# Two hybrid layers, mixer stage: PSUM banks of the fills and the levels, and the order on TensorE, ScalarE, VectorE and GpSimd

### Which function is being tuned?

```python
h = rms_norm(x, attn_pre_g) * (1.0 + scale1) + shift1
proj = h @ w_in
# y_a: index scores pick the top 128 keys per query, softmax over them, values
# y_b: retention, decay exp(|i - j| * log_g) within a chunk of 64, a state between chunks
# y_c: gated linear attention
    log_a = log_sigmoid(a_low @ w_a2 + b_a) / GLA_TAU
    b = cumsum(log_a, axis=1)                       # in a chunk of 64
    decay = exp(-abs(b[:, :, None] - b[:, None, :]))
    A = einsum("bthk,btshk,bshk->bhts", qc, decay, kc)
    intra = einsum("bhts,bshd->bthd", A, vc)
    inter = einsum("bthk,bhkd->bthd", qc * exp(b), S)
    S = exp(b_last) * S + einsum("bshk,bshd->bhkd", kc * exp(b_last - b), vc)
# y_d: differential attention, softmax of two score sets, w = p0 - lam * p1
y = concatenate([y_a, y_b, y_c, y_d]) @ w_out
x = x + gate1 * rms_norm(y, attn_post_g)
h = rms_norm(x, mlp_pre_g) * (1.0 + scale2) + shift2
y = square(relu(h @ mlp_w1)) @ mlp_w2
```

### What does the change do?

Five things change, in both layers' mixers.

- **Fill banks.** From the 12th tile on (`THREE = 11`) the fills rotate through banks 4, 5 and 7. A tile that goes into a bank for the first time waits for the copy of the last turned probabilities, which used these banks.
- **Places of the fills.** In attention and before the gated levels the steps stand at other points of PE's order; 18 steps that stood in the level loop stand ahead of it. The keys are turned through bank 0 under signals of their own, and their copy is a function, `gla_keys_act`.
- **Levels.** The pairs use two bank pairs in rotation (banks 0 to 3), so that a pair waits for the copy of the pair before the last. Two steps stand behind a level, and two behind a tile's values. DVE's products for the next tile stand behind level 2 of this one, and its distances at the tile's end.
- **Exponentials.** In attention ACT takes the exponentials of tile 2 in turn with four copies of turned tiles, and those of tile 3 ahead of a fill copy.
- **Output and norm.** The last output part is in bank 0. The turns of norm 2 for tiles 0 and 1 stand between output products, and ACT, DVE and POOL take the norm steps of the tiles in a matching order.

```diff
--- before.py
+++ after.py
@@ -2932,8 +2932,10 @@
...
+        THREE = 11
+
         def fill_bank(n):
-            return 6 + n % 2 if n < BOTH else 7
+            return 6 + n % 2 if n < BOTH else 7 if n < THREE else (4, 5, 7)[(n - THREE) % 3]
...
@@ -2951,6 +2953,8 @@
...
                     pe_.wait_ge(f_ev.sem, f_ev.at(fill_before(n) + 1))
+                elif n >= THREE:
+                    pe_.wait_ge(turn.copied.sem, probs_turned["a", NT - 1])
                 out = PS[:, fill_bank(n), 0:fill_cols(n)]
...
@@ -3198,11 +3202,11 @@
...
-        def attend_scores_pe(i):
+        def attend_scores_pe(i, heads=range(4)):
             s = (i + 1) * P
...
                 pe_.wait_ge(ix_relu.sem, ix_relu.at(3 * IH))
-            for h in range(4):
+            for h in heads:
                 if i >= 1:
...
@@ -3321,7 +3325,7 @@
...
         gA = pT[:, 1, :, :]
-        kd_turned = [0]
+        keys_turned, keys_copied = sig("keys_turned"), sig("keys_copied")
         UNITS = 2 * (LEVELS + 1)
...
@@ -3340,17 +3344,23 @@
...
         def gla_keys_pe():
+            pe_.wait_ge(rt_ev.sem, rt_ev.at(len(RET)))
             pe_.wait_ge(g_dec.sem, g_dec.at(2))
-            turn.pe([(kd[:, i * P:(i + 1) * P], slice(i * P, (i + 1) * P)) for i in range(NT)])
-            kd_turned[0] = turn.turned.n
+            for i in range(NT):
+                mm = pe_.transpose(PS[:, 0, i * P:(i + 1) * P], kd[:, i * P:(i + 1) * P], ident)
+            mm.then_inc(keys_turned.sem, keys_turned.up())
+
+        def gla_keys_act():
+            act_.wait_ge(pv_mm.sem, pv_mm.at(4))
+            act_.wait_ge(keys_turned.sem, keys_turned.at(1))
+            act_.activation(PT[:, 0:512], PS[:, 0, :], ACT.Copy).then_inc(keys_copied.sem, keys_copied.up())
...
         def gla_states_pe():
-            pe_.wait_ge(turn.copied.sem, kd_turned[0])
-            pe_.wait_ge(rt_ev.sem, rt_ev.at(len(RET)))
+            pe_.wait_ge(keys_copied.sem, keys_copied.at(1))
             for c in range(7):
...
@@ -3363,8 +3373,8 @@
...
                 n = UNITS * i + 2 * lev + pair
-                if n >= 3:
-                    pe_.wait_ge(ga_ev.sem, ga_ev.at(n - 2))
+                if n >= 2:
+                    pe_.wait_ge(ga_ev.sem, ga_ev.at(n - 1))
                 for h in (2 * pair, 2 * pair + 1):
...
@@ -3372,7 +3382,7 @@
...
                         a_, b_ = levels_of(i)[hp, o:o + P], levels_of(i)[hp, LEVELS * P + o:LEVELS * P + o + P]
-                    mm = pe_.matmul(PS[:, 2 * (n % 3) + h % 2, 0:P], a_, b_, start=True, stop=True, tile_position=(32 * h, 0))
+                    mm = pe_.matmul(PS[:, 2 * (n % 2) + h % 2, 0:P], a_, b_, start=True, stop=True, tile_position=(32 * h, 0))
                 mm.then_inc(ga_mm.sem, ga_mm.up())
...
@@ -3433,15 +3443,12 @@
...
             if i >= 1:
-                products_dve(i)
-                if i + 1 < NT:
-                    distances_dve(i + 1)
                 dve_.wait_ge(pv_mm.sem, pv_mm.at(8 + i))
...
                     dve_.wait_ge(ga_mm.sem, ga_mm.at(n + 1))
-                    bank = PS[:, 2 * (n % 3):2 * (n % 3) + 2, 0:P]
+                    bank = PS[:, 2 * (n % 2):2 * (n % 2) + 2, 0:P]
                     dst = gA[:, 2 * pair:2 * pair + 2, :]
...
@@ -3450,12 +3457,16 @@
...
                         dve_.copy_predicated(dst, m, bank).then_inc(ga_ev.sem, ga_ev.up())
+                if lev == 2 and i + 1 < NT:
+                    products_dve(i + 1)
             dve_.wait_ge(intra_mm.sem, intra_mm.at(i + 1))
...
             dve_.tensor_tensor(y, y, PS[:, 0:4, 0:64], ALU.add).then_inc(pv_ev.sem, pv_ev.up())
+            if i + 2 < NT:
+                distances_dve(i + 2)
...
@@ -3789,6 +3800,9 @@
...
+        def part_bank(n):
+            return 0 if n == len(PARTS) - 1 else 7
+
...
@@ -3797,10 +3811,12 @@
...
             for n, (t, half) in enumerate(PARTS):
-                if n:
+                if part_bank(n) == 0:
+                    pe_.wait_ge(df_exp.sem, df_exp.at(2 * (4 * NT - 1)))
+                elif n:
                     pe_.wait_ge(part_ev.sem, part_ev.at(n))
                 for k in range(4):
-                    mm = product(PS[:, 7, :], hT[:, k, t * P:(t + 1) * P], w[:, k, half * 512:(half + 1) * 512], start=k == 0, stop=k == 3)
+                    mm = product(PS[:, part_bank(n), :], hT[:, k, t * P:(t + 1) * P], w[:, k, half * 512:(half + 1) * 512], start=k == 0, stop=k == 3)
                     if k == 3:
...
@@ -4018,9 +4034,11 @@
...
             attend_scores_pe(0)
-            fill_to(52)
+            fill_to(48)
+            for h, upto in enumerate((49, 50, 52, 54)):
+                attend_scores_pe(1, (h,))
+                fill_to(upto)
             mark("probs0")
-            attend_scores_pe(1)
             attend_probs_pe(0)
...
@@ -4035,9 +4053,11 @@
...
                 fill(1)
+            fill_to(70)
             mark("probs2")
             attend_probs_pe(2)
-            fill_to(71)
+            fill_to(72)
+            mark("values2")
             attend_values_pe(2)
...
@@ -4055,24 +4075,31 @@
...
             mark("low")
+            fill_to(114)
             low_turn_pe()
-            fill_to(116)
+            fill_to(117)
             low_pe()
-            fill_to(126)
+            fill_to(124)
+            mark("decay")
+            fill_to(131)
             mark("keys")
             gla_keys_pe()
-            fill_to(128)
+            fill_to(133)
+            gla_states_pe()
+            fill_to(146)
             mark("states")
-            gla_states_pe()
             for i in range(NT):
...
                     gla_level_pe(i, lev)
-                    fill(3)
+                    fill(2)
                 mark(("gla", i))
                 gla_values_pe(i)
+                if i + 1 < NT:
+                    fill(2)
             fill_to(8 * len(FILL))
...
             pe_.wait_ge(ga_ev.sem, ga_ev.at(UNITS * NT))
+            pe_.wait_ge(f_ev.sem, f_ev.at(len(FILL) - 1))
             for b in range(4):
...
@@ -4087,7 +4114,7 @@
...
                     diff_scores_pe(n)
-                part(3, ("probs", i))
+                part(3 if i + 1 < NT else 5, ("probs", i))
                 diff_probs_pe(i)
...
@@ -4104,17 +4131,19 @@
...
             out_rest_pe(w, 0, (0, 1))
-            out_rest_pe(w, 1, (0, 1))
             for k in (6, 7):
                 y_turn_pe(k)
-            out_rest_pe(w, 2, (0, 1))
+            out_rest_pe(w, 1, (0, 1))
             pe_.wait_ge(yturn.copied.sem, yturn.turned.n)
-            for t in range(3):
+            for t in range(2):
                 out_rest_pe(w, t, (2, 3))
+            out_rest_pe(w, 2, (0, 1, 2, 3))
+            norm2.pe(0)
             out_begin_pe(3)
-            out_rest_pe(w, 3, (0, 1, 2, 3))
-            for t in range(3):
-                norm2.pe(t)
+            out_rest_pe(w, 3, (0, 1))
+            norm2.pe(1)
+            out_rest_pe(w, 3, (2, 3))
+            norm2.pe(2)
...
@@ -4169,30 +4198,36 @@
...
             fill_act("probs0")
-            for i in range(NT):
-                for h in range(4):
-                    attend_exp_act(i, h)
-                probs_act(i, pv_mm.at(i) if i else 0)
-                fill_act(f"values{i}" if i < 2 else f"probs{i}")
-                if i < 2:
-                    fill_act(f"probs{i + 1}" if i == 0 else "values1")
-                if i == 1:
-                    for b in range(4):
-                        turn_act(TB[:, 8 + b, :])
-                    fill_act("probs2")
-                if i == 2:
-                    fill_act("probs3")
+            for h in range(4):
+                attend_exp_act(0, h)
+            probs_act(0, 0)
+            fill_act("values0")
+            fill_act("probs1")
+            for h in range(4):
+                attend_exp_act(1, h)
+            probs_act(1, pv_mm.at(1))
+            fill_act("values1")
+            for b in range(4):
+                turn_act(TB[:, 8 + b, :])
+                attend_exp_act(2, b)
+            fill_act("probs2")
+            probs_act(2, pv_mm.at(2))
+            fill_act("values2")
+            for h in range(4):
+                attend_exp_act(3, h)
+            fill_act("probs3")
+            probs_act(3, pv_mm.at(3))
             silu_act(B_G, 8)
...
             low_act()
+            fill_act("decay")
+            gla_exp_act()
+            gla_levels_act(0)
             fill_act("keys")
-            gla_exp_act()
-            act_.wait_ge(pv_mm.sem, pv_mm.at(4))
-            turn_act(PT[:, 0:512])
+            gla_keys_act()
+            gla_levels_act(1)
             fill_act("states")
-            gla_levels_act(0)
-            gla_levels_act(1)
             for i in range(NT):
...
@@ -4219,12 +4254,13 @@
...
                 back1.squares(t)
+            for t in range(2):
                 norm2.squares(t, back1.added, back1.added.at(t + 1))
...
             norm2.squares(2, back1.added, back1.added.at(3))
+            norm2.low_act(1)
```

(4 more changed lines are left out.)

12 lines of the change are left out of this document (8 added, 4 removed).

### Where does the old version spend its time?

The page is one execution under the profiler, slowest core; times in us unless marked ns, Lnnn a source line. Parts: engine busy times, 40 slices in busy tenths (PEclk is TensorE's granted clock), DMA queues, the critical chain, the costliest instruction groups (busy, mean ns, idle before and its releaser), DMA issues.

```text
span 3068.7 us, 40575 instructions
## 1 busy us (share of the span) xinstructions
PE 2763.3 (90%) x16483; PEld 1790.0 (58%) x16483; DVE 1329.3 (43%) x2725; ACT 675.8 (22%) x1537; POOL 245.3 (8%) x369
## 2 busy tenths in 40 slices
PE   6998888899798888779888999999999888899998
PEld 3545787464333333334445468888744555588887
DVE  3643455452111111256543567754457435423343
ACT  2134232111111111122311433310122204333100
POOL 0000000001111111112010011100021100100000
PEclk9999899999899999889999999999999889999999
DMA  6104444167999998651101136532211010122320
GB/s 227 55 28 166 139 167 153 40 261 308 419 389 396 417 396 361 250 216 56 42 14 55 37 119 217 206 129 83 97 64 42 28 56 28 55 83 83 109 104 28
DMA packets 146814, 469.88 MB, mean 153 GB/s; under 512 B 15389, under 2 KB 28731, under 8 KB 120519
## 3 DMA queue, kind: packets, MB, share of 16 engines
q1 hardware_dynamic: 126468, 416.19, 35.7%
q0 software_dynamic: 18912, 50.36, 4.4%
q10 hardware_dynamic: 1251, 0.77, 0.1%
HBM read 460.90 MB, written 26.28 MB: 159 GB/s over the span
## 4 chain that ended last, share of the span: by engine, by line
PE 44%; DVE 8%; ACT 2%; issue 1%; POOL 0%; DVEq 0%; ACTq 0%; POOLq 0%
PE ps_l L2655 37%; PE ps_l L3173 2%; DVE pT_notsel_l L3150 1%; DVE small_l L3148 1%; PE ps_l L76 1%; PE ps_l L3375 1%; DVE pT_notsel_l L3140 1%; DVE small_l L3492 0%; PE ps_l L3255 0%; PE ps_l L159 0%; DVE pT_notsel_l L2898 0%; ACT work_l L3236 0%; PE ps_l L3827 0%; DVE x L2900 0%; ACT arena_l L2990 0%
## 5 line engine op out<-in xcount | busy, mean ns | idle before, releaser
L2148 PE MATMUL ps_m<-w_m,gatheredT_m 128*64 128x512 f32 (+1 forms) x816 | 308.5, 647 | 52.7 <-issue 50.0
L2655 PE MATMUL ps_l<-ring_l,hT_l 128*128 128x256 f32 (+3 forms) x960 | 323.6, 484 | 7.6 <-ACT arena_l L2990 7.3
L2655 PE MATMUL ps_l<-early,hT_l 128*128 128x512 f32 (+1 forms) x576 | 268.9, 604 | 18.7 <-ACT arena_l L3823 9.6
L2655 PEld LDWEIGHTS ps_l<-ring_l,hT_l 128*128 128x128 f32 x960 | 183.1, 198 | 120.1 <-issue 88.8
L2148 PEld LDWEIGHTS ps_m<-w_m,gatheredT_m 128*64 128x64 f32 (+1 forms) x816 | 108.4, 165 | 188.1 <-issue 185.8
L2655 PE MATMUL ps_l<-hT_l,ring_l 128*128 128x256 f32 (+1 forms) x704 | 183.8, 410 | 3.1 <-ACT gla_l L2992 1.4
L2266 DVE TENSOR_TENSOR silu_m<-silu_m,ps_m 128x256 f32<-128x256 f32 x42 | 17.7, 421 | 365.1 <-ACT silu_m L2218 365.0
L2655 PEld LDWEIGHTS ps_l<-early,hT_l 128*128 128x128 f32 x576 | 105.9, 197 | 119.5 <-issue 91.3
L369 PE MATMUL ps_a<-arena_a,ring_a 128*128 128x512 f32 (+2 forms) x496 | 169.8, 519 | 0.9 <-DVE arena_a L516 0.9
L2655 PE MATMUL ps_l<-ring_l,arena_l 128*128 128x256 f32 x768 | 169.1, 379 | 0.7 <-ACT arena_l L168 0.7
L2655 PEld LDWEIGHTS ps_l<-ring_l,arena_l 128*128 128x128 f32 x768 | 145.8, 190 | 21.4 <-ACT arena_l L168 1.6
(11 more groups left out here) (620 smaller groups left out, 4306.9 us busy)
## 6 DMA issues: line engine op xcount, KB each, us to landing
w_m<-in_exp_w_gate SPq DMA_DIRECT2D x51, 1024.0 KB
w_m<-in_exp_w_up SPq DMA_DIRECT2D x51, 1024.0 KB
w_m<-in_exp_w_down SPq DMA_DIRECT2D x51, 1024.0 KB, 12.0
ring_l<-in_mlp_w SPq DMA_DIRECT2D x22, 2048.0 KB, 8.2
ring_a<-in_mod_w SPq DMA_DIRECT2D x12, 2048.0 KB, 9.0
pT_notsel_l<-in_mod_w POOLq DMA_DIRECT2D x24, 1024.0 KB, 5.6
early<-in_mlp_w SPq DMA_DIRECT2D x10, 2048.0 KB, 8.3
ring_a<-in_w_mod SPq DMA_DIRECT2D x9, 2048.0 KB, 9.1
```

Of the source, the lines that this page charges most:

```text
L2148: mm = pe_.matmul(PS[h * rows:(h + 1) * rows, 2, :], hg[s % 2][:, k, h * rows:(h + 1) * rows], gu_w[w][:, k, :, :], start=k == 0, stop=k = ...
L2655: mm = pe_.matmul(out, lhsT, rhs, start=start, stop=stop, **group)
```

### How fast was the old version?

| | us |
|---|---|
| median of 3 runs | 3068.52 (3068.41 to 3074.16) |
| span of the profiled execution | 3068.7 |
| TensorE busy | 2763.3 (90%) |
| VectorE busy | 1329.3 (43%) |
| ScalarE busy | 675.8 (22%) |
| GpSimd busy | 245.3 (8%) |
| mixer of layer 0, attention to the second norm | 1463.5 to 1809.4 |

### What did the forecast say?

TensorE, busy 2763.3 of 3068.7 us, bounds the kernel; its idle time and low clock count. Per layer 10.6 + 31.7 + 5.0 + 2.7 = 50.0, 54.4 in layer 1; 104.4 less 3.5 per layer gives 2971 us, range 2954 to 3008.

### Faster or slower?

Run time went down by 3.2%.

The changed kernel takes 2970.23 us (median of 4 runs, 2966.99 to 2972.76), the kernel before 3071.06 beside it; the ratio is 0.9676, 95% interval 0.9664 to 0.9689. The forecast was 2971, the range 2954 to 3008. The profiled execution, the fastest of the four, spans 2965.2 us, 103.5 less than before; the medians differ by 100.8.

What follows compares the result with a forecast made beforehand.

Steps and rivals of the forecast that it cites:

- Attention, 10.6: Attention stretch: waits for exponentials and fill copies go and clock returns, less shared-bank turns; 10.6 us gained per layer.
- the 5.1 of clock to come back: Attention: full-speed work missing at granted clock 0.92, 5.4 us less 0.3 left out, returns with the waits.
- The heads of row 1: Attention's scores, heads now one by one with fills between: counted at nothing, since they still wait for DVE's maxima.
- C without the waits, 42.8: Decay and states stretch: 40.1 less 11.9 of waits and clock, plus 14.6 of moved fill steps, 42.8 us.
- rival 1: Decay and states: keys' turn becomes the wait, chain 1 to 2 us late, clock falls behind; 2981 us, chance 0.12.
- the wait of 7.18: First level's wait for seven state updates, 7.18 us; 13 fill steps, 10.3 us, were to cover it.
- The loop, 52.8: Level loop: 50.1 us from unit steps at full clock plus 2.7 for DVE products ahead of copies; 87.2 to 52.8.
- The margin of 0.2: Level loop, two bank pairs: DVE's copies end 1.31 us after a level's start, within the 1.50 period, so no wait.
- rival 4: Level loops: clock stays low for short pauses at each pair of banks; 3091 us, slower than before, chance 0.03.
- Output parts, 5.0: Differential attention: last output part, with its own bank and earlier issue, loses its 3.15 us wait; 5.0 us per layer.
- Norm, 2.7: Output and norm: last norm turn comes 45.6 instead of 48.3 us after the output product's start; 2.7 us per layer.
- The allowance, 3.5 per layer: Both layers' mixers: 3.5 us per layer held back for stretches where some other pause still lowers the clock.

Runs made afterwards that it cites:

- the heads as before: Changed kernel with six fill steps again ahead of the four heads of attention's second row and two behind; 2961.5 us.
- the run with the steps back: Changed kernel with the 13 fill steps between the states and the first level put back into the level loop; 2974.8 us.
- the run of one step: Changed kernel with one fill step behind each level instead of two, the other 28 ahead of the loop; 3025.8 us.
- the split run: Changed kernel with one fill step per level and DVE's two products apart, behind level 2 and level 4; 2984.4 us.
- run 15: Not a run's number: the words are "the split run" followed by "15 of 28 levels"; the split run took 2984.4 us.
- the last kernel: Changed kernel with four fills before the second row's first head, one behind each, and products split behind levels 2 and 4; 2962.4 us.

### Why was the prediction right, point by point?

- **Attention, 10.6.** Measured 5.6 in layer 0 and 11.8 in layer 1. The waits went as forecast: layer 0's idle time fell from 9.0 to 2.6, by 6.4, which is 5.7 + 0.7. The term that failed there is the 5.1 of clock to come back: the stretch has 0.92 before and after. The cause is the step "The heads of row 1 ... I count at nothing". The idle time is nearly the same either way, 1.6 and 1.9, but before it was two waits behind a long run of fills, and now it is one, earlier, after which the clock falls for about 10 us; with the heads as before, the stretch took 56.4. The value was too high by 5 in layer 0. In layer 1, where 12.0 was forecast, it was too high by 0.2 in the changed kernel, and by 3.4 or 6.5 in the traces with 60.3 and 63.4. The 0.9 against it, for shared banks, no run shows by itself.
- **C without the waits, 42.8.** Measured 42.81 in both layers. The sum was right to a tenth, and PE is busy throughout, so the keys' turn met kd in time: rival 1 (half a microsecond of margin, 0.12) did not come. kd was ready 0.9 us ahead of the turn. One step of the reasoning was wrong: the wait of 7.18 that the 13 steps were to cover was only 3.8 in the run with the steps back; the other 3.4 went because DVE's state updates no longer stand behind work that waited for ACT. With 10.3 us of cover the total is the same.
- **The loop, 52.8.** Measured 52.60. 0.50 of wait and 0.3 of late start per tile stand for the 0.9 that I had taken; the period of 1.50 holds. The margin of 0.2 that I called the thinnest held.
- **The clock, rival 4, chance 0.03.** It did not come in the changed kernel, where the loop's clock is 1.00. But the low clock came one fill step away, for another reason than the rival's: its short pauses at each pair, by themselves, lowered nothing. The trace before could not show how close it was; with the run of one step known, I would have given it 0.1 or more. The Trainium skill, "TensorE: Matmul & The Clock Gate", section "A second HAM failure mode: psum-queue depth-cycling", speaks of frequent micro-idles between groups that cycle through banks; that the banks are few is the prediction's addition. The traces don't bear the rule out here: in the split run 15 of 28 levels that took 0.3 us longer left the clock at 1.00, and one pause of 1.07 us among such levels took it to 0.50.
- **Output parts, 5.0.** Measured 4.5 in each layer, and 4.5 and 4.3 by putting it back.
- **Norm, 2.7.** Measured 2.4 and 2.7. The last turn comes 45.9 us after the output product's start (1754.60 less 1708.73), where 45.6 was forecast and 48.3 stood before. The forecast names no wait for it; tile 2's wait of 3.37 is gone, and tile 3's turn now waits 3.48.
- **The allowance, 3.5 per layer.** It was meant for clock falls of an unknown place, and the one in layer 0's attention (about 5) was just that. Without it the sum is 104.4, and the mixers gave 99.1: 5.3 less, where 7.0 was allowed. The last digits are luck. The span fell by 4.4 more outside the stretches of the forecast, so it ended at 2965.2, 6 under the forecast of 2971. The forecast meets the median because it takes span and median as equal, as they were within 0.2 before, while afterwards the profiled execution was the fastest of four.

### What carries over to other kernels?

Build the sum from idle time per stretch plus the granted clock's missing share, then check it by unit steps at full clock. For the loop the first way gives 87.2 - 12.6 - 9.6 - 14.6 = 50.4, the second 50.1, and the last kernel, whose loop has no wait left, took 50.0. When fill work is spread over a loop, look at the longest single pause among light matmuls, and not only at the sum of the pauses: 6.7 us in short ones kept the full clock. Putting DVE's two products at two places instead of one was worth 19 and 22 us per layer in the light loop and 2.6 in the fuller one. Put fills ahead of the wait that comes first, with a bank in reserve; a wait moved earlier and made longer can cost more clock than it saves.

### What did the runs show of the hardware?

- In a loop of one fill step per level the granted clock fell to 0.50 behind each of the three pauses of 1.07 us that began at 1.00. It stayed there for 27 us the first time, while PE was busy 4.00 of every 4.00 us in the windows shown, and for 65 us in layer 1. With the same matmuls and no listed wait over 0.23 us it kept 1.00 in both layers.
- A longer pause does not always lower the clock: three of six waits of 1.68 us, with two fill steps per level, were followed by 1.00 throughout.
- Behind a wait of 1.93 us in the same code of attention the clock fell in layer 0 in all ten traces, and in layer 1 in eight; layer 1's stretch took 57.1, 60.3 or 63.4 us, and nothing between.
- Where no clock fall comes between, stretches of some 50 us repeat to 0.01 to 0.02 us from run to run (42.80 to 42.81, 52.59 to 52.60).
